# Order of the retention rounds in a two-block fp32 network: first logits, key rotation, gate and later products moved

## The edit

Only the list `ORDER2` changes; every engine does the same operations on the same tiles.

```diff
-        ORDER2 = """rb swa0 s0.0 swq s0.1 ra0 s0.2 swk s0.3 tv s0.4 s0.5 rq L0 s0.6 s0.7 lg0 s1.0 e0 s1.1 E0 s1.2 lg1 s1.3
-                    s1.4 E1 rk s1.5 s1.6 T0 s1.7 tk M0 s2.0 e1 sc s2.1 O0 qd s2.2 M1 T1 s2.3 sp0 s2.4 s2.5 O1 sp1 s2.6
-                    swa1 sp2 s2.7 on0 s3.0 e2 s3.1 ro s3.2 ot0 ra1 s3.3 bn s3.4 s3.5 ev0 nm s3.6 s3.7 s4.0 e3 ty s4.1
-                    tg s4.2 sg yo s4.3 s4.4 s4.5 L1 s4.6 s4.7 lg2 s5.0 e4 s5.1 E2 s5.2 lg3 s5.3 s5.4 E3 T2 s5.5 M2
-                    s5.6 s5.7 O2 s6.0 e5 s6.1 T3 M3 s6.2 s6.3 s6.4 O3 s6.5 s6.6 on1 s6.7 s7.0 e6 s7.1 ot1 s7.2 ev1
+        ORDER2 = """rb swa0 s0.0 swq s0.1 ra0 s0.2 swk s0.3 tv s0.4 s0.5 rq s0.6 s0.7 L0 s1.0 e0 s1.1 lg0 s1.2 rk s1.3 E0
+                    s1.4 lg1 s1.5 s1.6 s1.7 tk s2.0 e1 E1 sc s2.1 T0 s2.2 M0 qd s2.3 sp0 s2.4 O0 s2.5 M1 T1 sp1 s2.6
+                    s2.7 O1 sp2 s3.0 e2 s3.1 ro swa1 tg s3.2 on0 s3.3 bn ot0 s3.4 ra1 s3.5 sg ev0 s3.6 nm s3.7 s4.0 e3
+                    s4.1 s4.2 ty s4.3 yo s4.4 s4.5 s4.6 L1 s4.7 s5.0 e4 lg2 s5.1 s5.2 E2 lg3 s5.3 s5.4 E3 s5.5 T2 M2
+                    s5.6 s5.7 s6.0 e5 O2 s6.1 T3 M3 s6.2 s6.3 s6.4 O3 s6.5 s6.6 on1 s6.7 s7.0 e6 s7.1 ot1 s7.2 ev1
                     s7.3 s7.4 s7.5 s7.6 s7.7 e7""".split()
```

## The program it belongs to

```python
def second_block(x, ...):
    h = rms_norm(x, ln1_g[l])
    proj = h @ w_in[l] + b_in[l]
    rq, rk, rv, rg, aq, ak, av, gate_a, gate_b = jnp.split(proj, SPLIT_IDX, axis=-1)
    rq = rotary(rq.reshape(B, S, RET_HEADS, RET_QK_DIM), pos)
    rk = rotary(rk.reshape(B, S, RET_HEADS, RET_QK_DIM), pos)
    ry = retention_chunkwise(rq, rk, rv.reshape(B, S, RET_HEADS, RET_V_DIM))
    ry = head_group_norm(ry, ret_norm_g[l]).astype(x.dtype)
    branch_a = (jax.nn.silu(rg) * ry) @ w_ret_out[l]
    aq = rotary(aq.reshape(B, S, ATTN_Q_HEADS, ATTN_HEAD_DIM), pos)
    ak = rotary(ak.reshape(B, S, ATTN_KV_HEADS, ATTN_HEAD_DIM), pos)
    ay = sliding_window_sink_attention(aq, ak, av.reshape(B, S, ATTN_KV_HEADS, ATTN_HEAD_DIM), attn_sinks[l])
    branch_b = ay.reshape(B, S, ATTN_Q) @ w_attn_out[l]
    ...
```

## The kernel as it stood

| what | us |
|---|---|
| time, median of 3 runs (2129.85 to 2132.35) | 2130.13 |
| profiled execution, its own time | 2135.17 |
| its span | 2133.4 |
| TensorE busy in the span | 2012.8 (94%) |
| the four retention rounds, 1256.02 to 1556.14 of the span | 75.05, 75.02, 75.05, 75.00 |
| TensorE busy in them | 66.47, 68.07, 68.11, 67.99 |
| VectorE busy in them | 48.51, 43.62, 43.56, 45.20 |
| one group of three slab products, start to start | 0.69 |
| one `lg` token on VectorE (five operations) | 2.6 |
| one rotation on VectorE (three operations), undisturbed | 2.1 |

### One profiled run, no edit

How to read it: one execution, slowest core, us unless ns; L and a number is a source line. 1 busy time by engine, 2 the same in 40 slices (tenths; PEclk the granted TensorE clock), 3 DMA queues, 4 the chain that set the end, 5 groups by cost and what they waited for, 6 DMA issues and landing times.

```text
span 2133.4 us, 29401 instructions
## 1 busy us (share of the span) xinstructions
PE 2012.8 (94%) x11050; PEld 1633.0 (77%) x11050; DVE 979.2 (46%) x1586; ACT 694.4 (33%) x1390; POOL 853.8 (40%) x415
## 2 busy tenths in 40 slices
PE   5899999999989999999999989889889999999996
PEld 4777777777767887888888777777778878787885
DVE  4666766676653122211212355745642326337162
ACT  3333333333333223332324333443432232222131
POOL 3332433243324445544444432323234455435454
PEclk9999999999999999999999999999999999999998
DMA  3121112111113243333233321111124323323221
GB/s 130 60 70 39 48 50 69 39 48 50 60 40 89 88 149 104 116 99 99 88 99 99 109 80 60 59 49 59 60 70 138 98 71 110 97 89 106 86 95 59
DMA packets 50101, 172.15 MB, mean 81 GB/s; under 512 B 6512, under 2 KB 7280, under 8 KB 49776
## 3 DMA queue, kind: packets, MB, share of 16 engines
q1 hardware_dynamic: 49888, 169.10, 24.9%
q10 hardware_dynamic: 144, 2.10, 0.3%
HBM read 166.98 MB, written 4.19 MB: 80 GB/s over the span
## 4 chain that ended last, share of the span: by engine, by line
PE 79%; DVE 13%; issue 3%; ACT 2%; POOL 2%; DMA 0%; DVEq 0%; SPq 0%; POOLq 0%; ACTq 0%
PE bank L281 23%; PE bank L283 22%; PE bank L282 22%; PE bank L1433 3%; PE bank L1422 2%; PE bank L1416 2%; PE bank L923 1%; POOL slab_lo L271 1%; DVE att_neg_max L1161 1%; PE bank L1601 1%; PE bank L1614 1%; DVE logits L2020 1%; DVE ret_g_raw L1136 1%; ACT slab_hi L266 1%; DVE cols L1893 1%
## 5 line engine op out<-in xcount | busy, mean ns | idle before, releaser
L271 POOL TENSOR_TENSOR slab_lo<-slab_raw,slab_hi 128x1024 fp32r<-128x1024 f32 x302 | 739.9, 2458 | 1124.8 <-ACT slab_hi L266 1124.7
L281 PE MATMUL bank<-u_hi,slab_hi 128*128 128x512 f32 x1584 | 662.7, 418 | 12.3 <-DVE u_lo L462 3.5
L283 PE MATMUL bank<-u_hi,slab_lo 128*128 128x512 f32 x1584 | 622.7, 393 | 0.0
L282 PE MATMUL bank<-u_lo,slab_hi 128*128 128x512 f32 x1584 | 621.3, 392 | 0.0
L266 ACT CAST slab_hi<-slab_raw 128x1024 fp32r<-128x1024 f32 x302 | 314.1, 1046 | 270.3 <-PE bank L283 270.1
L281 PEld LDWEIGHTS bank<-u_hi,slab_hi 128*128 128x128 f32 x1584 | 300.3, 190 | 77.4 <-issue 10.3
L283 PEld LDWEIGHTS bank<-u_hi,slab_lo 128*128 128x128 f32 x1584 | 299.2, 189 | 64.9
L282 PEld LDWEIGHTS bank<-u_lo,slab_hi 128*128 128x128 f32 x1584 | 300.8, 190 | 53.4 <-issue 2.6
L281 PE MATMUL bank<-hidden_hi,slab_hi 128*128 128x512 f32 x432 | 169.9, 393 | 8.0 <-DVE hidden_lo L1280 8.0
L282 PE MATMUL bank<-hidden_lo,slab_hi 128*128 128x512 f32 x432 | 169.2, 392 | 0.0
L283 PE MATMUL bank<-hidden_hi,slab_lo 128*128 128x512 f32 x432 | 169.0, 391 | 0.0
(11 more groups left out here) (341 smaller groups left out, 2780.6 us busy)
## 6 DMA issues: line engine op xcount, KB each, us to landing
slab_raw<-slabs SPq DMA_DIRECT2D x302, 512.0 KB, 3.5
residual<-x_t SPq DMA_DIRECT2D x2, 2048.0 KB, 8.7
residual_store<-residual SPq DMA_DIRECT2D x1, 2048.0 KB, 9.0
residual<-residual_store ACTq DMA_DIRECT2D x1, 2048.0 KB, 8.2
out_t<-residual SPq DMA_DIRECT2D x8, 256.0 KB, 2.0
cos_ret<-cos_r SPq DMA_DIRECT2D x1, 256.0 KB, 3.7
sin_ret<-sin_r SPq DMA_DIRECT2D x1, 256.0 KB, 4.0
cos_att<-cos_a SPq DMA_DIRECT2D x1, 256.0 KB, 4.6
```

Of the source, the lines that this page charges most:

```text
L271: pool.tensor_tensor(w_lo[s][:], raw[s][:], w_hi[s][:].bitcast(F32), ALU.subtract).then_inc(s_lo, 1)
L281: pe.matmul(bank, w_hi[s][:, k, :], x_hi[:, k, :], start=first, stop=False)
L282: pe.matmul(bank, w_hi[s][:, k, :], x_lo[:, k, :], start=False, stop=False)
L283: mm = pe.matmul(bank, w_lo[s][:, k, :], x_hi[:, k, :], start=False, stop=last)
```

## Forecast, written ahead of the run

TensorE was taken to set the time, stopping for VectorE. Per round, 2.0 us of remaining new wait + 0.75 at later products - 1.6 gained = 1.15 us, 4.6 in four, so about 2135 us, range 2123 to 2143.

## Measured

Slower: a run takes 0.97% more time than it did.

The changed kernel takes 2152.45 us (2149.50 to 2153.23, 4 runs) against 2131.24 us for the kernel before in the same comparison: ratio 1.0097, 95% interval 1.0080 to 1.0115. It is slower by about 21 us. The profiled execution took 2151.98 us with a span of 2150.2 us.

The account below looks back on a forecast made before the run.

Parts of the forecast that it names:

- the first half of the new order: Up to the retention output: TensorE's removed waits less the longer one at the key's transposes gain 1.6 us a round.
- the sum: Per round: 2.0 us of new wait plus 0.75 us at later products less 1.6 us gained, 1.15 us slower.
- the 2.8 us that were forecast: At the key's transposes: TensorE arrives earlier and a wait of some 2.8 us stays.
- A wait of 3.5 us: At the output's transposes: TensorE newly waits 3.5 us a round for the late norm.
- one collision: Ahead of the norm: one two-tile product waits for GpSimd's subtraction, 2.88 us for 0.69; new wait then 2.4 us.
- two: Ahead of the norm: two products in a row meet GpSimd's subtraction; the wait at the output's transposes is 4.6 us.
- The 1.5 us that the forecast set against it: At the second logits: their vanished wait and the order around them pay some 1.5 us of the new wait.
- The later products: Behind the retention output: evacuating the fifth slab before the third mask costs these products 0.75 us.
- The three terms: Per round: 1.6 us gained before the retention output, 2.0 us lost at the output's transposes, 0.75 us lost at later products.
- The forecast's other side: Gate and rotation miss GpSimd: new wait 0.4 us, 1.95 us gained a round, 2122 us; faster by over 0.2%: 0.24.

## Looking back

### Why the prediction was right in direction and wrong in size

The forecast was 2135 us; the kernel takes 2152.45 us, ratio 1.0097 (1.0080 to 1.0115). Slower was right, the size was not. Two steps of the forecast failed: the first half of the new order (up to the retention output) was to gain 1.6 us a round and gained nothing, and the sum had no term for TensorE's clock, which fell and added some 10.6 us of busy time in the four rounds.

**The main cause.** The new order puts the second attention rotation and the two gate products between the group norm's statistics and the norm, and there the gate products meet GpSimd's subtraction of the next slabs: the second product takes 2.89 us where it takes 0.68 us undisturbed (in the last round both are held, 2.92 and 2.83 us). Before the change a gate product was held up as long, but behind the norm. Now the norm is late, TensorE waits for it at the transposes of the normed output (11.7 us in four rounds, 2.4 us in three of them and 4.6 us in the last), and TensorE's clock is lower in each of these rounds than before (0.92 to 0.96 of full speed against 0.98). With GpSimd's subtraction held back until the norm was written, and nothing else altered, the kernel took 2134.35 us (ratio to the kernel before 1.0013, 1.0004 to 1.0023): the gate product took 0.68 us, the wait fell to at most 0.2 us, the clock was 0.98 again, and the four rounds took 300.14 us against 299.13 us before and 319.14 us with the change. With the rotation alone put back ahead of the statistics it took 2136.79 us (1.0013 to 1.0036), with a wait of at most 0.4 us and the same clock. In both runs TensorE has four stretches at half clock in the rounds, (0.50), as before the change, where the changed kernel has ten. Two different ways to end the wait each give back most of the 21 us.

The Trainium skill's page "GPSIMD Engine Reference", section "Specifications", says that GpSimd shares its SBUF interfaces with VectorE and that instructions with two SBUF inputs, or in a mode that uses two ports, contend with it. The trace agrees: the gate product, with two SBUF inputs, went from 0.68 to 2.89 us, and the norm, which reads PSUM, took 1.90 us beside the running subtraction as well as without it.

**Step by step.**

- *The first half of the new order, up to the retention output, was to gain 1.6 us a round in waits.* This step failed; it gained nothing. In the third round the retention output starts 31.5 us after the round's head (the last of the small VectorE copies with which it begins) in both kernels (1439.90 less 1408.38; 1447.91 less 1416.43), and TensorE's waits up to it sum to 17.3 us in the four rounds before and 17.4 us after. The waits at the first logits (in all rounds but the first) and at the first transposes did go, but the key's transposes wait 3.8 us in these three rounds, before 1.9 us, and not the 2.8 us that were forecast. The 1.6 us were too much even with 2.8 us: in an ordinary round the two waits that went were 1.1 and 0.9 us, which less 0.9 us of longer wait leaves 1.1 us; 1.6 comes out only with the 4.2 us of the first round averaged in. On VectorE the first slab's bias addition, now ahead of the key's rotation, took 1.91 us in place of 0.49 us, as it ran while GpSimd subtracted (1424.16 to 1426.55 us). The third round, before and after:

```profile
1419.52 0.49 DVE L1066 TENSOR_SCALAR ret_q_raw<-ret_q_raw,round_bias 128x512 f32<-128x512 f32 x1
1424.93 1.91 DVE L1066 TENSOR_SCALAR ret_q_raw<-ret_q_raw,round_bias 128x512 f32<-128x512 f32 x1
```

  The 1.4 us more that it took exceed the 1.0 us by which the key's wait exceeded the forecast, but no run took this hold-up away by itself.
  The forecast asked what GpSimd would hold up in the second half and did not ask it in the first. With only the first half of the new order the kernel took 2140.56 us (ratio 1.0026 to 1.0060), so the half that was to gain cost time there.
- *A wait of 3.5 us was to appear at the output's transposes, 2.4 us with one collision and 4.6 us with two.* Right in kind and near in size: 2.4, 2.4, 2.4 and 4.6 us, 2.9 us on average. The 1.5 us that the forecast set against it, the second logits' wait, went as forecast (5.5 us in four rounds, now none), so 1.5 us a round remained where the sum had 2.0. With only the second half of the new order the waits were the same, and the kernel took 2145.12 us (ratio 1.0048 to 1.0081).
- *The later products were to lose 0.75 us a round, as the fifth slab's result is taken out of PSUM ahead of the third mask.* The size is right: behind the retention output the waits at the transposes of the probabilities and at the products with the values went from 0.5 + 6.0 to 8.4 + 1.3 us in four rounds, 0.8 us a round. No run moved this one step alone.
- *What the sum left out.* It counted waits as idle time alone. The three terms came out at 0, 1.5 and 0.8 us a round; in four rounds that is, but for rounding, the 9.4 us by which TensorE is idle more (38.8 against 29.4 us). With a gain of nothing in the first half the same sum would have given 2141 us, still 11 us too little. The rest is the clock: TensorE's busy time for the same operations grew by 10.6 us (267.67 to 278.27 us), and the rounds by 20.0 us. The clock's part is the larger one, and the sum of the forecast had no term for it.
- *The forecast's other side: without the meeting with GpSimd the new wait shrinks to 0.4 us and the kernel takes 2122 us.* With GpSimd held back the wait did shrink, to 0.2 us, but the kernel was no faster than before (ratio 1.0004 to 1.0023): the gain in the first half, on which this rested, was not there.

**What stays open.** Which wait is followed by a low clock can't be told from these runs. Nine useless products ahead of the wait at the output's transposes gave a full clock behind it (1.00 in place of 0.79), but a clock of 0.66 behind the next wait, where it had been 1.00; that kernel took 2147.15 us (1.0052 to 1.0086 against 1.0080 to 1.0115 for the change, so the gain is not clear), and the clock over its rounds was no higher in all. The runs that end the new wait keep the key's transposes' wait of 12.0 us and still have 0.98 throughout, while the first half alone, with nearly the same wait there, has 0.95 and 0.96 in two rounds. The added waits do not always bring the low clock: with the order of before up to the retention output and the new order behind it, the rounds had 9.3 us of added waits but only 1.8 us of added busy time, and grew by 11.05 us and not by 20.0. The split of the 20 us into idle time and clock is an account from rows; which stretches ran at half clock in a run was not under control.

### What to carry to other kernels

When VectorE operations are moved in a shared order, look up for each of them which GpSimd work runs at the new place: one product of 0.68 us became 2.89 us here, and ahead of an input that TensorE waits for. Holding GpSimd back by one wait can repair this without touching the order: here it brought the ratio to the kernel before from 1.0097 to 1.0013. And price a new wait of TensorE with the clock in mind: the rows of the rounds (length and granted clock) show what the list of waits does not.

### What was not expected of the hardware

- Waits that are much alike are followed by different clocks. With the old first half and the new second half, two rounds with waits of 8.9 and 8.4 us ran at 1.00 and 0.96, and took 75.46 and 77.49 us.
- A bias addition with a single SBUF tile and a column as inputs was held up by GpSimd just as the products of two tiles were: 1.91 us against 0.49 us.
- The hold-up does not shrink with the operation. In the changed kernel's third round a VectorE operation on a 128x4 tile (a maximum and a change of sign) took 2.42 us in place of 0.23 us, beside a subtraction on GpSimd of 2.37 us:

```profile
1433.95 2.42 DVE L1162 TENSOR_SCALAR att_neg_max<-att_neg_max,round_sinks 128x4 f32<-128x4 f32 x1
1433.98 2.37 POOL L271 TENSOR_TENSOR slab_lo<-slab_raw,slab_hi 128x1024 fp32r<-128x1024 f32 x1 [7.42 <-ACT slab_hi L266]
```
